# Encoder block with S5 and short convolution: norm weight spread on TensorE, exponents filled on chip, S5 products regrouped and put first, three-product tables, gates in place

### Which function is being tuned?

```python
def reference(x, meta, ...):                       # x (4, 2048, 2048) f32
    h_stream = concat([meta_b, x], axis=1)         # 16 meta tokens ahead
    h = rms_norm(h_stream, g_mix_pre[l])
    proj = h @ w_in[l]                             # 2048 -> 8192
    u_s, x_c, b_c, c_c, gl_s, gl_c = split(proj)
    y_s = s5_bidirectional(u_s, lam_re, lam_im, log_dt, b_re, b_im, c_re, c_im, d_skip)
    y_s = gelu(y_s)
    y_s = y_s * sigmoid(y_s @ w_glu[l] + b_glu[l])
    y_s = y_s @ w_s_up[l]
    y_c = (b_c * centred_dwconv3(c_c * x_c, conv_w[l], conv_b[l])) @ w_c_up[l]
    merged = sigmoid(gl_s + gb_s) * y_s + sigmoid(gl_c + gb_c) * y_c
    h_stream = h_stream + rms_norm(merged @ w_o[l], g_mix_post[l])
    h = rms_norm(h_stream, g_ffn_pre[l])
    gate, up = split(h @ w_ffn_in[l])              # 2048 -> 2 * 5632
    f = (silu(gate) * up) @ w_ffn_out[l]
    h_stream = h_stream + rms_norm(f, g_ffn_post[l])
    return h_stream[:, N_META:]

def s5_bidirectional(...):                         # 64 groups of 16 channels, 64 complex states each
    for direction in range(2):
        # A_bar = exp(lambda * dt); B_bar = (A_bar - 1) / lambda * B
        # s_t = A_bar * s_(t-1) + B_bar u_t;  y += Re(C s)
```

### Which lines change?

- The norm weight comes as a 64 KB array of three bf16 parts that add up to f32; 16 matmuls with a selecting matrix spread it over 128 partitions, and ScalarE and VectorE copy the result to `gpre`.
- The table of exponents is written by 36 GpSimd memsets instead of a load of 589 KB.
- The fourth input tile comes and is normed in two halves; the edge tile moves two places back; the normed tiles of the first nine places use four buffers instead of two.
- On TensorE stream S has the first priority; stream D's matmul groups are recorded in pieces of eight; the scheduler's cost of a half-array product is halved, and it may wait 0.09 us for an operation of higher priority.
- S5 products: those with 64 output columns alternate between the two halves; in the output stage the full-array products come first, then those of 64 rows.
- Both complex products of the tables use three multiplications with precomputed sums; the reduction of the angle rounds on ScalarE (a magic constant) instead of VectorE.
- Gates of the convolution branch are merged in the tile that holds the tanh, with four such tiles in turn; gate 10 is computed early instead of late.

```diff
-LATE = (6, 8, 10, 12, 14)
-EARLY = (1, 3, 5, 7, 9, 11, 13, 15)
+LATE = (6, 8, 12, 14)
+EARLY = (1, 3, 5, 7, 9, 10, 11, 13, 15)
...
         base = self.BASE_D[eng] if self.stream == "D" else self.BASE[self.stream]
+        if eng == "pe" and self.stream == "S":
+            base = -50000
...
-                i = min((i for i in ready[e] if at[i] <= t + 1e-9), key=lambda i: self.ops[i].prio)
+                i = min((i for i in ready[e] if at[i] <= t + 0.09), key=lambda i: self.ops[i].prio)
+                t = max(t, at[i])
...
-        fns = [one(*it[:5]) for it in items]
-        self.add("pe", fns, sum(max(0.06, it[5] / 2400.0 + 0.0025) for it in items), reads, writes, lag=lag)
+        n = self.PIECE if self.stream == "D" else len(items)
+        for i in range(0, len(items), n):
+            part = items[i:i + n]
+            self.add("pe", [one(*it[:5]) for it in part], sum(max(0.025, it[5] / 2400.0 + 0.0025) for it in part), reads, writes, lag=lag)
...
+    def fill(self, out, val, reads, writes):
+        self.add("pool", [lambda e: e.memset(out, val)], 0.15, reads, writes)
...
-    slot_of = lambda i: i % 2 if i < 14 else (0, 1, 2, 3)[i % 4]
+    slot_of = lambda i: (0, 1, 4, 5)[i % 4] if i < 9 else i % 2 if i < 14 else i % 4
...
+    XSE = [S.tile("xs%d" % (4 + i), [128, D], BF16, 109632 + 4096 * i) for i in range(2)]
+    XS = dict(enumerate(XS + [None, None] + XSE))
...
-    tiles = [("own", t) for t in range(4)] + [("edge", 0)] + [("own", t) for t in range(4, 8)] + [("far", t) for t in range(8)]
+    tiles = [("own", t) for t in range(6)] + [("edge", 0)] + [("own", t) for t in range(6, 8)] + [("far", t) for t in range(8)]
...
+            for h in range(2 if i == 3 else 1):
+                c = slice(1024 * h, 1024 * h + 1024) if i == 3 else slice(0, D)
+                S.dma("sp", xb[:, c], xseq[r0:r0 + 128, c], 524288 if i == 3 else 1048576, slot + "h" * h, writes=[key + (h,)] if i == 3 else [key + (0,), key + (1,)])
...
+    S.dma("sp", g96[:], g96_d, 65536, "g96", writes=["g96"])
+    S.dma("sp", cb[:, 0:144], cb_d[:, 0:144], 36864, "cb", writes=["cb"])
     S.memset(small[:, 62:63], 1.0, [], [("small", 62)])
     S.act(small[:, 61:62], small[:, 62:63], AF.Sqrt, 1, [("small", 62)], [("small", 61)])
     for i in range(4):
         load_x(i)
-        if i == 0:
-            S.dma("sp", cb[:], cb_d, 114688, "cb", writes=["cb"])
-            S.dma("sp", gpre[:], gains_d[0], 1048576, "gpre", writes=["gpre"])
+    S.dma("sp", cb[:, 144:464], cb_d[:, 144:464], 81920, "cbr", writes=["cbr"])
+
+    GP = [("gpt", q) for q in range(3)]
+    S.copy(gpt[:], g96[:], 128, ["g96"], GP)
+    S.tt(g96[:], g96[:], gpt[:], ALU.subtract, 128, ["g96"] + GP, ["g96"])
+    S.copy(gpt[64:128, :], g96[64:128, :], 128, ["g96"], GP[1:])
+    S.tt(g96[96:128, :], g96[96:128, :], gpt[96:128, :], ALU.subtract, 128, ["g96"] + GP[1:], ["g96"])
+    S.copy(gpt[96:128, :], g96[96:128, :], 128, ["g96"], GP[2:])
+    for w in range(4):
+        S.mms([(ps[w][:, 128 * c:128 * c + 128], mk(sel, [[0, 128]], off=4 * w + c), gpt[:], c == 0, c == 3, 256) for c in range(4)],
+              ["cb"] + GP, [("ps", w)])
+        if w % 2:
+            S.copy(gpre[:, 512 * w:512 * w + 512], ps[w][:], 512, [("ps", w)], [("gpre", w)])
+        else:
+            S.act(gpre[:, 512 * w:512 * w + 512], ps[w][:], AF.Copy, 512, [("ps", w)], [("gpre", w)])
+    GPRE = [("gpre", w) for w in range(4)]
+
+    for m in range(18):
+        ev = expo[:].rearrange("p (m b d g) -> p m b d g", m=18, b=8, d=2)[:, m]
+        for d in range(2):
+            e = (m + 1, 8 - m)[d] if m < 8 else (-(m - 7), -(16 - m))[d] if m < 16 else (8, 1)[m - 16]
+            S.fill(ev[:, :, d, :], float(e), [], ["expo"])
...
-    for (dst, src, n, name) in ((lam, lam_d, 98304, "lam_s"), (expo, cf_d[:, 0:1152], 589824, "expo"), (vecs, vecs_d, 69632, "vecs"),
-                                (kpos, cf_d[:, 1152:1412], 133120, "kpos")):
+    for (dst, src, n, name) in ((lam, lam_d, 98304, "lam_s"), (vecs, vecs_d, 69632, "vecs"), (kpos, cf_d, 133120, "kpos")):
...
+    ASUM, WSUM = ARE[:, 512:1024], AIM[:, 512:1024]
+    S.tt(ASUM, ARE[:, 0:512], AIM[:, 0:512], ALU.add, 512, [kr, ki, ("wtab", 0), ("wtab", 1)], [("tbK", 2)])
+    S.tt(WSUM, WR, WI, ALU.add, 512, [("wtab", 0), ("wtab", 1), ("tbK", 2)], [("tbK", 3)])
...
-        S.tt(v4(ta), cc(BR), aa(WR), ALU.mult, 1024, [pk, w0], [ka])
-        S.tt(v4(tb), cc(BI), aa(WI), ALU.mult, 1024, [pk, w1], [kb])
+        ka_s, kw_s = ("tbK", 2), ("tbK", 3)
+        re2 = mk(pB[:, 0, :], [[256, 2], [1, 128]])
+        im2 = mk(pB[:, 1, :], [[256, 2], [1, 128]])
+        S.tt(bsum[:], re2, im2, ALU.add, 256, [pk], ["bsum"])
+        S.tt(im2, im2, re2, ALU.subtract, 256, [pk], [pk])
+        cs = lambda i: mk(bsum[:, i, :], [[16, 8], [0, 8], [1, 16]])
+        S.tt(v4(ta), cc(BR), aa(WSUM), ALU.mult, 1024, [pk, kw_s], [ka])
+        S.tt(v4(tb), cs(0), aa(WI), ALU.mult, 1024, ["bsum", w1], [kb])
         S.tt(ww(0), ta, tb, ALU.subtract, 1024, [ka, kb], [("Wt", 0)])
-        S.tt(v4(ta), cc(BI), aa(WR), ALU.mult, 1024, [pk, w0], [ka])
-        S.tt(v4(tb), cc(BR), aa(WI), ALU.mult, 1024, [pk, w1], [kb])
+        S.tt(v4(tb), cc(BI), aa(WR), ALU.mult, 1024, [pk, w0], [kb])
         S.tt(ww(1), ta, tb, ALU.add, 1024, [ka, kb], [("Wt", 1)])
-        S.tt(v4(ta), cc(CR), aa(ARE), ALU.mult, 1024, [pk, kr], [ka])
-        S.tt(v4(tb), cc(CI), aa(AIM), ALU.mult, 1024, [pk, ki], [kb])
+        S.tt(v4(ta), cc(CR), aa(ASUM), ALU.mult, 1024, [pk, ka_s], [ka])
+        S.tt(v4(tb), cs(1), aa(AIM), ALU.mult, 1024, ["bsum", ki], [kb])
         S.tt(m1(0), ta, tb, ALU.subtract, 1024, [ka, kb], [("M1_%d" % p, 0)])
-        S.tt(v4(ta), cc(CR), aa(AIM), ALU.mult, 1024, [pk, ki], [ka])
         S.tt(v4(tb), cc(CI), aa(ARE), ALU.mult, 1024, [pk, kr], [kb])
         S.stt(m1(1), ta, -1.0, tb, ALU.mult, ALU.subtract, 1024, [ka, kb], [("M1_%d" % p, 1)])
...
-        S.ts(tB[:, 0:W], tA[:, 0:W], 1.0 / TWO_PI, None, ALU.mult, None, W, TK, ["trB"])
-        S.stt(tA[:, 0:W], tB[:, 0:W], -TWO_PI, tA[:, 0:W], ALU.mult, ALU.add, W, TK + ["trB"], TK)
-        S.act(SN[d][:, W:2 * W], tA[:, 0:W], AF.Sin, W, TK, [("SN%d" % d, 1)], scale=SIN_S)
-        S.act(SN[d][:, 0:W], tA[:, 0:W], AF.Sin, W, TK, [("SN%d" % d, 0)], scale=-SIN_S)
-        ab = tB[:, 0:W].bitcast(F32)
-        S.act(ab, tA[:, 0:W], AF.Abs, W, TK, ["trB"])
-        S.act(CO[d][:], ab, AF.Sin, W, ["trB", ("small", 63)], ["CO%d" % d], bias=halfpi, scale=-SIN_S)
+        S.act(tB[:, 0:W], tA[:, 0:W], AF.Identity, W, TK + [("small", 60)], ["trB"], bias=magic)
+        S.stt(tA[:, 0:W], tB[:, 0:W], MAGIC, tA[:, 0:W], ALU.subtract, ALU.subtract, W, TK + ["trB"], TK)
+        S.act(SN[d][:, W:2 * W], tA[:, 0:W], AF.Sin, W, TK, [("SN%d" % d, 1)], scale=-SIN_S * TWO_PI)
+        S.act(SN[d][:, 0:W], tA[:, 0:W], AF.Sin, W, TK, [("SN%d" % d, 0)], scale=SIN_S * TWO_PI)
+        S.act(tB[:, 0:W], tA[:, 0:W], AF.Abs, W, TK, ["trB"])
+        S.act(CO[d][:], tB[:, 0:W], AF.Sin, W, ["trB", ("small", 63)], ["CO%d" % d], bias=halfpi, scale=-SIN_S * TWO_PI)
...
-            for hh in range(2):
-                uv = UB[p][:, 4 * hh + gq, :]
-                rhs = uv[:, 0:NP] if d == 0 else mk(uv, [[-1, NP]], off=NCH - 1)
-                for ri in range(2):
+            for ri in range(2):
+                for hh in range(2):
+                    uv = UB[p][:, 4 * hh + gq, :]
+                    rhs = uv[:, 0:NP] if d == 0 else mk(uv, [[-1, NP]], off=NCH - 1)
                     items.append((bs[ri][0][64 * hh:64 * hh + 64, 0:NP], Vst[p][:, d, hh, gq, 64 * ri:64 * ri + 64], rhs, True, True, NP))
...
+        o = lambda hh, gq: bs[hh][0][:, 128 * gq:128 * gq + 128]
         for d in range(2):
             items = []
+            if d == 0:
+                for gq in range(4):
+                    for dd in range(2):
+                        for hh in range(2):
+                            items.append((o(hh, gq), Mst[p][:, dd, hh, gq, :], UB[p][:, 4 * hh + gq, 2:130], gq == 0 and dd == 0, False, 128))
             for gq in range(4):
-                o = [bs[hh][0][:, 128 * gq:128 * gq + 128] for hh in range(2)]
-                if d == 0:
-                    for hh in range(2):
-                        for dd in range(2):
-                            items.append((o[hh], Mst[p][:, dd, hh, gq, :], UB[p][:, 4 * hh + gq, 2:130], gq == 0 and dd == 0, False, 128))
                 for ri in range(2):
                     for hh in range(2):
                         r0, r1 = 64 * hh, 64 * hh + 64
                         g = Gt[r0:r1, d, ri, gq, :]
                         if d == 1:
                             g = mk(g, [[-1, 128]], off=127)
-                        items.append((o[hh], M1[p][r0:r1, ri, 4 * d + gq, :], g, False, d == 1 and ri == 1 and gq == 3, 128))
+                        items.append((o(hh, gq), M1[p][r0:r1, ri, 4 * d + gq, :], g, False, d == 1 and ri == 1 and gq == 3, 64))
...
```

(107 more changed lines are left out.)

### Where does the old version spend its time?

How to read it: one execution, slowest core, us unless ns; L and a number is a source line. 1 busy time by engine, 2 the same in 40 slices (tenths; PEclk the granted TensorE clock), 3 DMA queues, 4 the chain that set the end, 5 groups by cost and what they waited for, 6 DMA issues and landing times.

```text
span 1822.4 us, 25372 instructions; the slowest of 8 cores (1807.9 to 1822.4 us)
## 1 busy us (share of the span) xinstructions
PE 1759.8 (97%) x9744; PEld 846.2 (46%) x9744; DVE 701.4 (38%) x828; ACT 491.8 (27%) x946; POOL 117.6 (6%) x226
## 2 busy tenths in 40 slices
PE   4899999999999999999899999999999999999998
PEld 2564555544444444444444444444444444444443
DVE  3475899887886554415611011010110100101023
ACT  4563756454555430114410000000000000101010
POOL 1000000000000011000000001000000000000000
PEclk9999999999999999999999999999999999999999
DMA  9745445456666889855954446455564431433457
GB/s 237 195 148 109 72 81 94 76 106 125 129 124 147 180 157 222 207 127 156 242 106 80 82 70 106 85 105 85 100 104 77 79 73 32 90 69 72 88 146 227
DMA packets 88662, 219.06 MB, mean 120 GB/s; under 512 B 34208, under 2 KB 34720, under 8 KB 83008
## 3 DMA queue, kind: packets, MB, share of 16 engines
q0 software_dynamic: 31744, 121.71, 39.8%
q1 hardware_dynamic: 53632, 90.58, 16.6%
q10 hardware_dynamic: 3168, 5.15, 0.8%
HBM read 303.32 MB, written 35.72 MB: 186 GB/s over the span
## 4 chain that ended last, share of the span: by engine, by line
PE 88%; DMA 8%; issue 1%; DVE 1%; ACT 1%; SPq 0%; POOL 0%; DVEq 0%; ACTq 0%; POOLq 0%
PE ps L219 87%; DMA xr<-xseq 2%; DMA wus<-w_in 2%; DMA wr<-w_in 1%; DMA xin<-xseq 1%; DMA gs_d<-ys 1%; DMA gs_d<-tc 0%; DVE os L244 0%; PE ps L225 0%; SPq L213 0%; DVE Pt L255 0%; POOL wus L213 0%; ACT hTf L233 0%; DVE Qt L241 0%; ACT Xt L235 0%
## 5 line engine op out<-in xcount | busy, mean ns | idle before, releaser
L219 PE MATMUL ps<-hN,wf 128*128 128x512 bf16 x2816 | 610.0, 380 | 4.8 <-DVE hN L259 4.0
L219 PEld LDWEIGHTS ps<-hN,wf 128*128 128x128 bf16 x2816 | 275.7, 98 | 338.0 <-issue 7.5
L219 PE MATMUL ps<-hT,wr 128*128 128x512 bf16 (+1 forms) x1888 | 368.1, 351 | 5.5 <-DMA wr<-w_in 4.2
L219 PE MATMUL ps<-wfo,agr 128*128 128x512 bf16 x1408 | 304.1, 379 | 0.0
L241 DVE TENSOR_TENSOR agr<-ps,sgt 128x512 bf16<-128x512 f32 x88 | 60.7, 691 | 538.1 <-PE ps L219 532.7
L219 PEld LDWEIGHTS ps<-hT,wr 128*128 128x128 bf16 x1888 | 178.5, 97 | 175.7 <-issue 14.6
L219 PEld LDWEIGHTS ps<-wfo,agr 128*128 128x128 bf16 x1408 | 137.8, 98 | 166.1
L235 ACT ACTIVATE sgt<-ps 128x512 f32<-128x512 f32 x88 | 52.4, 597 | 539.1 <-PE ps L219 539.1
L219 PE MATMUL ps<-wo,mgd 128*128 128x512 bf16 x512 | 111.5, 379 | 0.5 <-DVE mgd L244 0.5
L241 DVE TENSOR_TENSOR facc<-ps,gp2a 128x512 f32<-128x512 f32 x24 | 16.6, 691 | 212.2 <-ACT sqj L235 212.2
L235 ACT ACTIVATE sqj<-ps 128x512 bf16<-128x512 f32 x32 | 19.1, 597 | 273.2 <-PE ps L219 273.2
(11 more groups left out here) (136 smaller groups left out, 1351.3 us busy)
## 6 DMA issues: line engine op xcount, KB each, us to landing
wf<-w_ffn_in POOLq DMA_DIRECT2D x88, 512.0 KB, 6.3
wr<-w_in POOLq DMA_DIRECT2D x51, 512.0 KB, 5.8
wfo<-w_ffn_out POOLq DMA_DIRECT2D x16, 1408.0 KB, 9.7
xin<-xseq SPq DMA_DIRECT2D x16, 1024.0 KB, 8.3
yc_d<-ys SPq DMA_DIRECT2D x32, 256.0 KB, 3.3
yr<-yc_d SPq DMA_DIRECT2D x32, 256.0 KB, 10.4
wo<-w_o POOLq DMA_DIRECT2D x16, 512.0 KB, 12.8
xr<-xseq SPq DMA_DIRECT2D x16, 512.0 KB, 7.4
```

Source lines behind the costliest of these rows:

```text
L219: return lambda e: e.matmul(o, lhsT=l, rhs=r, start=st, stop=sp)
```

### How long did it take before?

| what | value |
|---|---|
| three timed runs | 1818.93, 1970.53 (median), 2008.89 us |
| profiled execution, its own time | 1823.45 us |
| span of its cores | 1807.9 to 1822.4 us |
| TensorE matmul busy (slowest core) | 1759.8 us, 97% |
| VectorE, ScalarE, GpSimd busy | 701.4, 491.8, 117.6 us |
| granted TensorE clock, mean by core | 0.995 to 0.998 |
| chain that ended last | PE 88%, DMA 8% |

### What was predicted before the run?

The prediction took TensorE, busy 1759.8 of 1823 us, as the bound; 4 + 2 + 3 + 4 + 6 + 5 = 24 us off 1819 to 1823 us gave 1798 us, range 1780 to 1816.

### What happened to the run time?

New time over old: 0.9958, so close to no change.

| | before | after |
|---|---|---|
| median, 7 runs each | 1822.54 us | 1814.77 us |
| ratio, 95% interval | | 0.9958 [0.9938, 0.9977] |
| span of the slowest core, profiled | 1822.4 us | 1813.7 us |
| span of the median core, profiled | 1817.0 us | 1803.7 us |

The ratios, and the medians given with the experiments, are of undisturbed executions; in some, of either kernel, one die or both run slower, and the long times come from those. A ratio need not be exactly the quotient of two medians. The change gains 0.4%, about 8 us, where 24 were forecast.

A forecast was written before the change was run, and what follows sets the result against it.

The forecast's parts named there:

- six savings of TensorE's time: Across the kernel: savings of 4, 2, 3, 4, 6 and 5 us, 24 us together.
- so time saved there counts: S5 products on TensorE: they share it with the big products, so shortening them shortens the kernel; no separate size.
- the ninth early gate: Convolution gates: one more computed early helps bring the scan chain forward; no size of its own, within a shared 5 us.
- Input stage: First 45 us: about 4 us from the norm weights' transfer, perhaps 2 from the exponents, about 3 from the transposes' waits.
- 64-row products grouped: S5 products of 64 rows: 55 ns each between full ones, 39 ns uninterrupted; grouping should save about 4 us.
- 64-column products with alternating halves: S5 products with 64 output columns, 19.6 us together: alternating halves may save a third, 6 us.
- S5 first and pieces of eight: TensorE order, with other changes: scan chain comes forward; only small holes after 100 us can close, about 5 us.
- Most of VectorE's saving buys nothing.: VectorE's shortened work: most of the time saved there was expected not to shorten the kernel; no term in the sum.
- The strongest way to the other side: Input stage: S5-first order starves it and reordered loads collide, opening 45 us of new holes: 1843 us; no separate chance.

### Why the forecast got the direction right and the size wrong

The forecast was 24 us, 1798 us in all, from six savings of TensorE's time that were added up; measured were about 8 us, 1814.77 against 1822.54 (ratio 0.9958, interval 0.9938 to 0.9977).

**The main cause.** The gated linear unit (GLU) needs two strands: TensorE's filling work (the rest of the input projection and the early gates) and the S5 branch, whose output goes through DRAM and comes back as 64 small loads, 59 of them on SyncE's queue. In the kernel before both end together in the median core: the last filling product starts at 649.9 us, the first GLU product at 650.2, and the loads of the first seven of the eight S5 blocks have all landed at 651.7. The change shortens the filling work but hardly the S5 branch. With gate 10 put back behind the GLU, the rest of the change ends the filling work at 634.3 us, 15.6 us sooner, yet the seventh S5 block (block 6, counted from 0) ends only 1.1 us sooner (600.1 against 601.2) and the GLU 0.9 us sooner (676.9 against 677.8): TensorE waited 7.9 and 6.2 us for the loads on the slowest core, and its mean granted clock was 0.83 from 640 to 680 us. The kernel took 1.0043 of the time before (1.0002 to 1.0084). Gate 10's 7.0 us of products, moved early, fill that wait, and with them the change takes 0.9958: in the median core the GLU ends 5.0 us sooner and has 7.0 us less behind it, 12.0 of the 13.4 us by which that core's span fell. The same gate moved early in the old kernel gains nothing (1.0003), for there it only makes the filling work longer. So the gain hangs on one gate's products, put into a wait that the rest of the change opened. One part does gain by itself, and it is the one that shortens both strands: the new order of the S5 products (0.9967) ends block 6 3.4 us, the filling work 3.3 us and the GLU 2.8 us sooner.

**The step that failed** is the sentence that the S5 products share TensorE with the big ones, "so time saved there counts", and with it the sum. A share of 97% busy says that TensorE is full on average; it does not say that the next stage waits for TensorE alone. Ahead of the GLU the loads of the S5 output were due within 2 us of the last filling product, so 15.6 us of TensorE's time saved there became 0.9 us at the GLU's end. The forecast named the ninth early gate only as one of several things that bring the scan chain forward. Alone in the old kernel it ends block 6 1.0 us later and the GLU 5.1 us later; what it does in the changed kernel is fill, and that is what paid. The measured time lies just inside the stated range, 1780 to 1816 us, but that is luck: the sum under it did not hold, and what saved it was the gate that the sum gave no price of its own.

**Term by term.**

- *Input stage, 9 us (4 for the norm weight's transfer, 2 for the exponents, 3 for waits of the transposes).* In the whole change the projection to the S5 input `u` ends at 168.3 us against 177.7, 9.4 us sooner; but the input part alone ends it only 5.1 us sooner, so the rest came with the scheduler's part (S5 products first on TensorE, filling work in pieces of eight), and the three terms were not measured apart. As time it was worth nothing by itself: the input part alone gives 1.0016, having waited 11.0 us for streamed weights on the slowest core where the old kernel waited 4.2, and ended the GLU 0.7 us later.
- *64-row products grouped, 4 us.* Right: 2.18 us of each output stage became 1.55, eight times, 5 us. The forecast read 55 ns each "where full ones stand between them"; the 64-row products ran in pairs in both orders, and the extra time was spent at every change between full and half array.
- *64-column products with alternating halves, 6 us.* Wrong: nothing. Eight of them take 0.63 us in both kernels, less than the 0.88 us that eight of 258 columns would take one after another at the pace of the GLU's products (128 of 512 columns in 27.8 us): they had overlapped before. Busy time over count had suggested it: 11.5 us for 128 is 90 ns, and one alone would need 109 at that pace. The two changes of order alone gave about 6 us (0.9967; 3 to 9 us by the interval), not 10.
- *S5 first and pieces of eight, 5 us through smaller holes.* Wrong in kind. Alone they cost about 18 us (1.0098); taken out of the whole change they are missed by 0.7% (1.0032 instead of 0.9958). They decide how the filler and the S5 branch share the engines. Alone they let the last S5 product slip from 646.7 to 662.1 us; without them the changed kernel has block 6 done 17 us sooner but the filling work 16 us later. Either way one strand waits for the other.
- *"Most of VectorE's saving buys nothing."* Right: with tables and angle reduction as before the changed kernel keeps its time, 0.9940 (0.9921 to 0.9960), and the last S5 product its place (641.9 us against 642.1).

The strongest way to the other side, that S5 first would starve the input stage, did not occur: with the scheduler's part alone the projection of `u` ends at 176.6 us, against 177.7 before.

**What stays open.** Why SyncE issues all these loads so late was read from the code, not tried: their target `gT` lies over buffers of the S5 tables (`M1` among them) that block 6 still reads, and after the change the first load is issued at 600.9 us in the median core, 0.8 us after block 6's last product. In the kernel before it is issued 6.4 us after that product (607.6 us), so the buffers are not the whole reason there. No run moved the loads. Which rule of the scheduler moves the two strands against each other was not separated. And the median core gained 13.4 us in the profiled executions where the slowest gained 8.7: after the change, two of the eight cores take 4 to 5 us longer in the output projection than the others, and one profile does not tell whether that is chance.

### What carries over to other kernels?

Where two strands meet, read from the trace by how much the second would be late if the first ended sooner, and cut a forecast of savings on the first to that, whatever share of the span its engine is busy. When a saving has opened such a wait, look behind the meeting point for work that can fill it. Test parts of a list-scheduled kernel in company as well as alone: a new order of issue gave -0.7% with the others and +1% without them.

### What did the runs show of the hardware?

- Half-array products overlapped in pairs in both orders tried: the weight load of the second of a pair starts 3 to 7 ns after that of the first, and a pair of 128 columns takes about 56 ns. What costs is the change between full and half array, about 0.1 us in the timelines (2.18 us against 1.55 with six changes fewer); the run with the new order alone, 48 changes fewer, gained 3 to 9 us.
- Small loads (32 KB) were a serial cost of the queue that issues them: most took 0.43 us each on SyncE, and with gate 10 late 31 of them and three stores took 17.6 us in a row (625.5 to 643.2 us) ahead of a stage that TensorE had reached.
- A wait cost more than its length: with two waits of 7.9 and 6.2 us the clock granted to TensorE was 0.83 on average from 640 to 680 us, and the GLU's products took 32.6 us besides the waits on that core, against 27.8 in the kernel before, where the clock was 1.00.
